# Modulation chunks in pairs, four projections taken block by block, and filler matmuls ahead of the expert tiles

## What was changed

w_mod's chunks are loaded in pairs, one of shift and one of scale, so that after each pair two blocks of xT can be scaled. The first four projections (r of m = 0 and 1, latent tokens) run two blocks at a time, a pair of chunks behind; 1 MB of w_in moves ahead in the load queue for them. `order` is new. Matmuls that nobody reads (keep_busy) are put in at four places between the last output projection and the first expert tile. The diff, cut to its core:

```diff
+        chunks = [4 * b + i for i in range(4) for b in range(2)]
...
-        planned(("modcol",), "dve")
-        for grp in range(2):
-            for k in range(KD):
-                planned(("scale", grp, k), eng_of(grp, k))
+        for i in range(4):
+            planned(("modcol", i), "dve")
+            for k in (2 * i, 2 * i + 1):
+                for grp in range(2):
+                    planned(("scale", grp, k), eng_of(grp, k))
...
-        order = r_jobs[0:4] + G[0] + r_jobs[4:6] + G[1] + r_jobs[6:8] + G[2] + r_jobs[8:10] + G[3]
-        order += [r_jobs[10], u_jobs[0]] + G[4] + [r_jobs[11], u_jobs[1]] + G[5] + u_jobs[2:4] + G[6] + u_jobs[4:6] + G[7]
-        order += u_jobs[6:10] + [("B", 0)] + u_jobs[10:12]
+        FIRST = 4
+        order = [r_jobs[0], r_jobs[1], r_jobs[3], r_jobs[4], r_jobs[2], r_jobs[5], r_jobs[6]]
+        later = r_jobs[7:12] + u_jobs
+        for s_ in range(NS):
+            order += G[s_] + later[2 * s_:2 * s_ + 2]
+        order += [later[16], ]
+        order.insert(order.index(("u", 3, 0)) + 1, ("B", 0))
...
-            for c in range(MC):
-                load_wmod(c)
-            sp.dma_start(w_r[:, :, 0:P], win[:, :, 512:512 + P]).then_inc(dm_wr_in, 16)
+            for n in range(MC):
+                load_wmod(n)
+                if n == 1:
+                    sp.dma_start(w_r[:, :, 0:2 * P], win[:, :, 512:512 + 2 * P]).then_inc(dm_wr_in, 16)
             sp.wait_ge(pe_job, pe_at[("xT", 1, KD - 1)])
             sp.dma_start(xc, t["ctx"].rearrange("t p d -> p t d")).then_inc(dm_x[2], 16)
-            sp.dma_start(w_r[:, :, P:512], win[:, :, 512 + P:1024]).then_inc(dm_wr_rest, 16)
+            sp.dma_start(w_r[:, :, 2 * P:512], win[:, :, 512 + 2 * P:1024]).then_inc(dm_wr_rest, 16)
...
-            act.wait_ge(mag_in, 1)
-            me.wait()
-            nc.scalar.activation(mag, mag, ACT.Exp).then_inc(trig_ready, 1)
-            after_evac(act, ("modcol",))
-            scale_xT(act, "act", 0)
-            scale_xT(act, "act", 1)
+            for i in range(4):
+                after_evac(act, ("modcol", i))
+                scale_xT(act, "act", i)
+                if i == 0:
+                    act.wait_ge(mag_in, 1)
+                    me.wait()
+                    nc.scalar.activation(mag, mag, ACT.Exp).then_inc(trig_ready, 1)
...
-            for grp in range(2):
-                normalise(grp)
-                take_xT(dve, "dve", grp)
-            for c in range(4):
-                take_mrow(c)
-            magnitudes(dve, me)
-            for c in range(4, MC):
-                take_mrow(c)
-
-
-            dve.wait_ge(pe_job, pe_at[("modcol",)])
             bm = small("bmod")
-            for h in range(2):
-                mc = banks[h][:, 0:16].rearrange("p (m v) -> p m v", v=2)
-                for dst, a in ((shcol, 0), (sccol, 8)):
-                    me.did(nc.vector.tensor_tensor(dst[:, h::2], mc[:, a // 2:a // 2 + 4],
-                                                   bm[:, a + h:a + 8:2].unsqueeze(2).to_broadcast([P, 4, 2]), ALU.add))
-            me.wait()
-            me.did(nc.vector.scalar_tensor_tensor(sccol, sccol, 1.0, small("g1").unsqueeze(2).to_broadcast([P, 8, 2]),
-                                                  ALU.add, ALU.mult))
-            me.wait()
-            nc.vector.nop().then_inc(dve_evac, 1)
-            scale_xT(dve, "dve", 0)
-            scale_xT(dve, "dve", 1)
-            powers_ratio(dve, me)
+
+            def columns(i):
+                dve.wait_ge(pe_job, pe_at[("modcol", i)])
+                k = 2 * i
+                for h in range(2):
+                    mc = banks[h][:, 0:16].rearrange("p (m v) -> p m v", v=2)
+                    for dst, a in ((shcol, 0), (sccol, 8)):
+                        me.did(nc.vector.tensor_scalar(dst[:, k + h], mc[:, a // 2 + i], bm[:, a + k + h:a + k + h + 1], None, ALU.add))
+                me.wait()
+                me.did(nc.vector.scalar_tensor_tensor(sccol[:, k:k + 2], sccol[:, k:k + 2], 1.0, small("g1")[:, k:k + 2].unsqueeze(2).to_broadcast([P, 2, 2]),
+                                                      ALU.add, ALU.mult))
+                me.wait()
+                nc.vector.nop().then_inc(dve_evac, 1)
+            normalise(0)
+            take_xT(dve, "dve", 0)
+            normalise(1)
+            take_mrow(0)
+            take_mrow(1)
+            take_xT(dve, "dve", 1)
+            for i in range(4):
+                if i:
+                    take_mrow(2 * i)
+                    take_mrow(2 * i + 1)
+                columns(i)
+                scale_xT(dve, "dve", i)
+                if i == 0:
+                    magnitudes(dve, me)
+                if i == 1:
+                    powers_ratio(dve, me)
             normalise(2)
+            take_xT(dve, "dve", 2)
...
-            def modulation(c):
-
-                pe.wait_ge(dm_wmod[c % 4], 16 * (c // 4 + 1))
-                if c == 0:
+            def modulation(n):
+
+                pe.wait_ge(dm_wmod[n % 4], 16 * (n // 4 + 1))
+                if n == 0:
                     pe.wait_ge(silu_done, 1)
-                if c >= 4:
-                    pe.wait_ge(mrow_ready, c - 3)
+                if n >= 2:
+                    pe.wait_ge(mrow_ready, n - 1)
                 for k in range(KD):
                     for h in range(2):
-                        mm = nc.tensor.matmul(banks[4 + c % 4][ST * h:ST * h + 2, 0:P], silu_c[:, k, :],
-                                              wmod[c % 4][:, k, P * h:P * h + P], start=(k == 0), stop=(k == KD - 1))
+                        mm = nc.tensor.matmul(banks[6 + n % 2][ST * h:ST * h + 2, 0:P], silu_c[:, k, :],
+                                              wmod[n % 4][:, k, P * h:P * h + P], start=(k == 0), stop=(k == KD - 1))
                 mm.then_inc(mrow_job, 1)
+
+            def columns(i):
+                if i == 0:
+                    after_evac(pe, ("xT", 1, 4))
+                    after_evac(pe, ("xT", 1, 5))
+                else:
+                    after_evac(pe, ("modcol", i - 1))
+                for b in range(2):
+                    pe.wait_ge(mrow_ready, 2 * i + b + 1)
+                    c = chunks[2 * i + b]
+                    for h in range(2):
+                        r_ = slice(ST * h, ST * h + 2)
+                        mm = nc.tensor.transpose(banks[h][:, 2 * c:2 * c + 2], mrow[h][:, P * c:P * c + P], ident[r_, r_])
+                mm.then_inc(pe_job, 1)
+
+            def first_jobs(i):
+                if i == 0:
+                    pe.wait_ge(dm_wr_in, 16)
+                    after_evac(pe, ("xT", 1, 6))
+                    after_evac(pe, ("xT", 1, 7))
+                for k in (2 * i, 2 * i + 1):
+                    for grp in range(2):
+                        after_evac(pe, ("scale", grp, k))
+                    for job in order[0:FIRST]:
+                        _, m, nn = job
+                        mm = nc.tensor.matmul(bank2(job)[:], w_r[:, k, P * m:P * m + P], xT[:, k, 512 * nn:512 * nn + 512],
+                                              start=(k == 0), stop=(k == KD - 1))
+                        if k == KD - 1:
+                            mm.then_inc(job2, 1)
             turn_xT(0)
             modulation(0)
             modulation(1)
             turn_xT(1)
-            for c in range(2, MC):
-                modulation(c)
-            after_evac(pe, ("xT", 1, 4))
-            after_evac(pe, ("xT", 1, 5))
-            for c in range(MC):
-                pe.wait_ge(mrow_ready, c + 1)
-                for h in range(2):
-                    r_ = slice(ST * h, ST * h + 2)
-                    mm = nc.tensor.transpose(banks[h][:, 2 * c:2 * c + 2], mrow[h][:, P * c:P * c + P], ident[r_, r_])
-            mm.then_inc(pe_job, 1)
+            columns(0)
+            for i in range(1, 4):
+                modulation(2 * i)
+                modulation(2 * i + 1)
+                columns(i)
+                first_jobs(i - 1)
+            first_jobs(3)
...
+            def keep_busy(bank, n):
+
+                for _ in range(n):
+                    nc.tensor.matmul(banks[bank][:, 0:P], ltri, ones, start=True, stop=True)
+
             for j in range(CH + 1):
                 if j < CH:
                     project(j, 0)
+                if j == CH:
+                    keep_busy(2, 8)
                 if j:
                     router(j - 1)
                 if 2 <= j < CH:
@@ -1736,11 +1780,14 @@
                 if j in (1, 2):
                     late_sum(j - 1)
             rank(CH - 2)
+            keep_busy(2, 8)
             rank(CH - 1)
             pe.wait_ge(S3["mul_ready"], 2 * CH)
             nc.tensor.matmul(banks[3][:, 0:16], ones, Acum[:, CH - 1], start=True, stop=True).then_inc(S3["rank_job"], 1)
+            keep_busy(4, 10)
             pe.wait_ge(S3["rr_ready"], 1)
             nc.tensor.matmul(banks[2][0:1, 0:P], rr[:, 1:2], ident, start=True, stop=True).then_inc(S3["rank_job"], 1)
```

(51 more changed lines are left out.)

## The program it belongs to

```python
mod  = (silu(c) @ w_mod + b_mod);  modc = (silu(c_ctx) @ w_mod + b_mod)
sh1, sc1, ga1, sh2, sc2, ga2 = split(mod, 6)            # each 1024 wide
p_lat = (rmsnorm(x, g1) * (1 + sc1) + sh1) @ w_in       # 1024 tokens
p_ctx = (rmsnorm(ctx, g1) * (1 + sc1c) + sh1c) @ w_in   # 256 tokens
u, r, q = split(p, [512, 1024])        # r: conv, gates, RG-LRU scans in two directions
s5  = bidirectional diagonal state-space scan of u, readout, GLU
lru = (scan forward + scan backward of r) * gelu(q)
x = x + ga1 * (concat(s5, lru) @ w_out)
x = x + ga2 * moe(rmsnorm(x, g2) * (1 + sc2) + sh2)     # top 1 of 4 groups, top 2 of its 4 experts
out = rmsnorm(x, final_g)
```

## Baseline

| quantity | value |
|---|---|
| median of 3 runs | 1101.58 us |
| the profiled execution's own time | 1101.75 us |
| its span in the profile | 1100.2 us |
| TensorE matmul busy | 1001.5 us, 91% |
| VectorE / ScalarE / GpSimd busy | 578.6 / 345.1 / 246.5 us |
| chain that ended last, TensorE's share | 77% |
| stretch 0 to 48 us: TensorE busy, DMA share | 26.80 us, 0.92 |
| stretch 150 to 200 us: TensorE / VectorE busy | 48.86 / 46.94 us |
| stretch 600 to 660 us: TensorE busy, granted clock | 48.74 us, 0.85 |

### One profiled run, no edit

One profiled execution on the slowest core, in us unless ns is written; L12 is line 12 of the kernel. 1 busy time (PEld: TensorE's weight loads), 2 busy tenths in 40 slices (PEclk: granted clock), 3 DMA queues, 4 the chain that ended last, 5 costly groups with the idle time before them and its releaser, 6 DMA issues.

```text
span 1100.2 us, 19612 instructions
## 1 busy us (share of the span) xinstructions
PE 1001.5 (91%) x7222; PEld 620.4 (56%) x7223; DVE 578.6 (53%) x1360; ACT 345.1 (31%) x490; POOL 246.5 (22%) x277
## 2 busy tenths in 40 slices
PE   3799999999999989999993799999999999999980
PEld 3544444457677664454553566667666666766650
DVE  5767999678999983675545122222222222222224
ACT  5528777714544422133231111111111111111114
POOL 3000000334113100001011233233333323333240
PEclk9899999999999999999995799999999999999995
DMA  9932344334232239352215898997664549999528
GB/s 321 328 117 77 94 155 128 88 77 108 64 93 47 65 85 370 122 173 78 106 48 201 301 368 287 330 309 226 193 182 119 196 106 336 333 372 375 146 48 315
DMA packets 110866, 205.91 MB, mean 187 GB/s; under 512 B 10005, under 2 KB 51617, under 8 KB 110442
## 3 DMA queue, kind: packets, MB, share of 16 engines
q1 hardware_dynamic: 93518, 175.66, 46.0%
q0 software_dynamic: 14736, 28.66, 11.4%
q10 hardware_dynamic: 2572, 1.06, 0.5%
HBM read 171.49 MB, written 27.05 MB: 180 GB/s over the span
## 4 chain that ended last, share of the span: by engine, by line
PE 77%; DVE 13%; ACT 4%; DMA 3%; issue 2%; POOL 0%; SPq 0%; POOLq 0%; DVEq 0%; ACTq 0%
PE bank L1795 13%; PE bank L1768 13%; PE bank L1777 13%; PE bank L1710 8%; PE bank L1542 6%; PE bank L1551 5%; PE bank L1573 3%; PE bank L1657 3%; PE bank L1502 3%; PE bank L1749 2%; DVE arena L1211 1%; PE bank L1588 1%; PE bank L1590 1%; DVE arena L1217 1%; PE bank L1603 1%
## 5 line engine op out<-in xcount | busy, mean ns | idle before, releaser
L885 ACT ACT_TABLE_LOAD x40 | 51.3, 1283 | 402.4 <-PE bank L1768 402.4
L1417 DVE TENSOR_TENSOR arena<-arena,bank 128x128 f32<-128x128 f32 x80 | 23.0, 287 | 240.5 <-ACT arena L885 187.8
L1768 PE MATMUL bank<-arena 128*64 128x256 f32 x1280 | 147.9, 384 | 1.4 <-DVE arena L1385 1.4
L1777 PE MATMUL bank<-arena 128*64 128x128 f32 x2560 | 146.5, 273 | 0.0
L1795 PE MATMUL bank<-arena 128*64 128x512 f32 x640 | 146.2, 598 | 0.0
L1777 PEld LDWEIGHTS bank<-arena 128*64 128x64 f32 x2560 | 142.5, 137 | 5.8
L1768 PEld LDWEIGHTS bank<-arena 128*64 128x64 f32 x1280 | 93.2, 139 | 65.9 <-issue 24.7
L1710 PE MATMUL bank<-arena 128*128 128x512 f32 x256 | 113.3, 597 | 1.5 <-DVE arena L1246 1.5
L635 POOL DMA_INDIRECT arena<-normed_tokens,arena x42 | 43.0, 1025 | 271.5 <-DVE arena L1394 255.6
L1795 PEld LDWEIGHTS bank<-arena 128*64 128x64 f32 x640 | 42.4, 136 | 75.2 <-issue 75.2
L1710 PEld LDWEIGHTS bank<-arena 128*128 128x128 f32 x256 | 47.6, 190 | 57.7 <-issue 54.9
(11 more groups left out here) (301 smaller groups left out, 1457.8 us busy)
## 6 DMA issues: line engine op xcount, KB each, us to landing
arena<-w SPq DMA_DIRECT2D x48, 2048.0 KB, 17.5
arena<-w_mod SPq DMA_DIRECT2D x24, 1024.0 KB, 10.2
arena<-arena SPq DMA_DIRECT2D x16, 288.0 KB, 3.8
arena<-x SPq DMA_DIRECT2D x2, 2048.0 KB, 10.0
arena<-w_out SPq DMA_DIRECT2D x4, 1024.0 KB, 14.8
arena<-x SPq DMA_DIRECT2D x8, 512.0 KB, 4.4
block_output<-arena SPq DMA_DIRECT2D x8, 512.0 KB, 2.9
normed_tokens<-arena SPq DMA_DIRECT2D x8, 512.0 KB, 3.0
```

Of the source, the lines that this page charges most:

```text
L885: A(sl, banks[0][:, 0:2 * HC], ACT.Silu).then_inc(S4["sl_ready"], 1)
L1768: mm = nc.tensor.matmul(banks[0][TT * g:TT * g + TT, 0:2 * HC], x_block(k), ew1[s_][:, k, 2 * HC * g:2 * HC * g + 2 * HC], start=(k == 0), ...
L1777: mm = nc.tensor.matmul(banks[1 + c][TT * g:TT * g + TT, 0:HC], x_block(k), ew3[s_][:, k, f0:f0 + HC], start=(k == 0), stop=(k == KD - 1))
```

## Measured

The kernel now needs 1.1% more time.

The changed kernel takes 1114.46 us (median of 4 runs, 1111.83 to 1116.26) against 1101.8 us: a ratio of 1.0112, 95% interval 1.009 to 1.0133, so slower by about 12.7 us. The forecast was 1106 us, range 1096 to 1111. The profiled execution took 1111.83 us, the shortest of the four, and its span is 10.0 us longer than before.

A forecast was written before the change was run, and what follows sets the result against it. The prediction took TensorE to bound the stretch where the change acts. From 1101.6 us it took 2.5 for the front, added 11 for the wait and restart at B, and took 4 for the fillers: 1106 us, range 1096 to 1111.

The forecast's parts named there:

- TensorE stands about 10 us ahead of B: End of the gate stage: TensorE idles about 10 us before B's transposes while VectorE finishes the last gates and B's table.
- The restart costs 1 us: After the idle stretch at B: TensorE restarts at the low clock for 1 us more, within a cost of 11 us.
- The front gives 2.5 us: Kernel start: projections moved into TensorE's waits for modulation weights and scaling gain 2.5 us, bubbles of the first gates included.
- The fillers give 4 us: Before the first expert tile: fillers keep the clock up, 2.9 us there and about 1.5 us on last logits and transposes.
- the gather outlasts the fillers: Before the first expert tile: some of the fillers' gain may be lost where the gather's wait lasts longer than they do.
- Sum: Whole kernel: 1101.6 less 2.5 (front) plus 11 (wait and restart at B) less 4 (fillers) gives 1106 us.

## Afterwards

### Why the prediction named the right side and the wrong size

The main cause of the longer time: in the new order the last gates stand some 17 us nearer the end of their stage (three u jobs behind them, where six stood), and TensorE, which takes its work in a fixed order, reaches B's transposes before VectorE has worked off those gates and built B's table. It stood there 9.80 us. With only B moved behind the last two u jobs the kernel took 1105.3 us where the change took 1116.9 on the same chip; with the old order put back (and with it two early projections instead of four) it took 1100.4 against 1101.9 before the change. The forecast had this wait and its size. It came out too low because front and fillers were to give 6.5 us together and 1.8 us came in the profiled execution, and because the other executions took up to 4.4 us longer than that one.

Point by point:

- *TensorE stands about 10 us ahead of B.* Right, in mechanism and size: 9.80 us in three traces and 9.79 in a fourth. The last gates start 17.7 us later (223.69 against 205.99), where 13 was said, but the 10 us did not hang on that: VectorE needed 18.4 us from their start to the end of its work on them and 3.6 for the table (4 to 5.6 was assumed), and TensorE had 12.3 us of work.
- *The restart costs 1 us.* Low. B's transposes took 1.94 us instead of 1.04, and the two jobs behind them 10.96 to 12.63 us instead of 10.49: 1.4 to 3.0 us.
- *The front gives 2.5 us.* It does up to the first gates (2.4 us, seven jobs at 96.03 against 98.4), but not at the end of the stage: the last gates start at 223.69 us, where 205.99 and three more jobs of 17.7 us give the same. This step failed by an omission. The forecast moved jobs and gates and did not ask what else hangs on them. The u jobs came forward against the loads of w_mod, which come in pairs of 1 MB blocks while the gate steps run, so GpSimd's store and gather of the first u block fell on the load of the fifth pair. VectorE waited 4.44 us for it, and TensorE 2.61 us at the seventh gates. With that store held back until the pair had landed, the pair took at most 7.3 us from its last issue (171.1 to 178.4), where it took 10.9 beside the u block, and TensorE went from the first gates to the last in 125.3 us, as before the change, and not in 127.7. So the collision is what took the 2.4 us.
- *The fillers give 4 us.* This step failed too. They give 0.8 us up to the first tile, and without them the kernel took 1116.8 us, with them 1116.9. The argument took the first product's 6.55 against 3.62 us as the prize, and mentioned as a mere deduction that the gather outlasts the fillers. That is what happened: the last fillers ended 2.3 us (in another execution 4.4 us) ahead of the transposes, and the first product took 5.69 to 6.62 us in all traces with fillers, 6.13 without. That more of them, up to the gather's end, would have brought it to 3.62 is not shown.
- *Sum.* Forecast +4.4, measured +12.7. In the profiled execution it was +11.8 at the state-space stage: 9.80 for B's wait, 1.4 for its restart, nothing from the front, and 0.6 because three u jobs take 17.7 us singly ahead of the last gates and took 17.0 in a row behind them (24.16 us for four, of which one is left with 7.13). From there to the end it was 1.8 less, +10.0 in all. So of the gap to the forecast the front's missing gain makes 2.5 us, the missing part of the 4 us behind the state-space stage 2.2 us, and the restart and the job places 0.8. The rest of the gap is that the median lies 2.6 us above the profiled execution, and the longest 4.4.

Where do the longer executions lose? In part in slow work behind the two waits. One of them, of 1116.7 us, was traced, with the fillers left out, which act only behind 590 us. It was 3.2 us behind the shortest by the state-space stage, though VectorE waited as long for the fifth pair (4.52 us) and TensorE as long for B (9.80 us): 1.2 us lie in the seventh gates, whose matmuls took 4.32 us instead of 3.10 behind a wait of 2.69 us, and 1.7 in the two jobs behind B. Holding the u store back removes the first of these waits, and the times spread less. With B last as well, ten runs lay between 1099.7 and 1101.1 us, where they had lain between 1101.6 and 1107.5, and the ratio to the kernel before went from 1.003 to 0.9994, with intervals that do not meet. With B where the change has it the ratio came to 1.0097, against 1.0112 and 1.0144 in two measurements of the change; the interval of the first meets it. The runs with the store held back were on another chip than those of 1.003 and 1.0144, each set against the kernel before on its own chip. So that the collision makes most of the spread is likely, not shown, and the 1.2 us traced at the seventh gates are only a part of it.

The Trainium skill, "DMA: Bandwidth & Descriptors", section "Queues, rings and completion order", says that each DMA engine takes turns, a packet at a time, among the queues that have work for it. By that rule a load shares its engines with another queue's traffic as soon as there is some; the traces agree on the sharing, with 10.9 us for the pair beside the u block and at most 7.3 us without it, and 5.8 us for the block's store beside the pair and 3.6 without it. They do not show whose packet an engine took when.

The Trainium skill, "Perfetto Trace Analysis", section "Matmul Optimizations", says that the matmul engine scales power with its use, so that matmuls should come back to back. The traces agree that an idle stretch makes what follows slower: behind 9.8 us without work the same transposes took 1.94 us instead of 1.04, at a granted clock of 0.50 from 245.8 to 247.7 us, the lower of its two levels (1.2 GHz).

### What to carry to other kernels

Where one engine's order is fixed, moving work ahead of a producer's trigger moves the consumer nearer to it: measure the latency from trigger to table (here 18.4 us plus 3.6 for the table, against 12.3 us of work) and keep at least that much independent work between the two. Look also at what each moved job triggers on the queues, as the transfers it starts will fall beside other loads. Fillers that end early pay little: with 2.3 us or more between the last of them and the next work, the first tile's product stayed at 5.69 to 6.62 us, and they gave 0.8 us in all up to it. Whether fillers that last to the gather's end pay was not tried.

### What the runs showed of the hardware

A long idle stretch costs TensorE more than itself, and not the same each time. After 9.8 us idle the two following jobs took 10.96, 12.09, 12.55 and 12.63 us in four traces of the same sequence, where 10.49 is their time at the full clock; after the 2.83 us wait at 39 us the first block of projections took 8.56 to 10.19 us instead of 7.13, and after a wait of 2.4 to 2.7 us at the seventh gates the same matmuls took 3.1 us in three traces and 4.32 in a fourth (granted clock from 210 to 212 us 1.00 in the three and 0.50 in the fourth). The granted clock between 206 and 264 us was 0.91 in the changed kernel, against 1.00 from 96 to 206. So a stall of 9.8 us should be priced here with 1.4 to 3.0 us on top, and one of 2.4 to 2.8 us with 0 to 3.1 us, and both widen the spread of the times.

VectorE and GpSimd were slower side by side. The third instruction of build_bt took 3.23 us before, while two int32 operations of GpSimd ran from 230.34 to 236.51 us, and 1.22 us in the changed kernel, where GpSimd was done with them at 230.2. GpSimd's two took 2.92 and 3.18 us beside VectorE's and 2.34 and 2.32 in the changed kernel, where VectorE stood idle for most of that time. That one instruction is the whole difference between 5.6 and 3.6 us for the table. With the old order put back it took 3.23 us again. What the two engines share there the traces do not show.
